# SSM readout and Toeplitz products issued over four 32-partition quarters of PSUM

**Trace summary.** The page is one execution under the profiler, slowest core; times in us unless marked ns, Lnnn a source line. Parts: engine busy times, 40 slices in busy tenths (PEclk is TensorE's granted clock), DMA queues, the critical chain, the costliest instruction groups (busy, mean ns, idle before and its releaser), DMA issues.

```text
span 588.2 us, 8825 instructions
## 1 busy us (share of the span) xinstructions
PE 555.7 (94%) x3502; PEld 450.6 (77%) x3502; DVE 358.7 (61%) x555; ACT 209.6 (36%) x328; POOL 53.9 (9%) x68
## 2 busy tenths in 40 slices
PE   5895999999999999998999969989999999999996
PEld 1223886566565677446999969979999999999996
DVE  5897684456554479995025897577545545454634
ACT  6616142202121110421076644355333444443323
POOL 0001111100000000115010673000000000000000
PEclk9898999979999999999999999989999999999998
DMA  8769876702229642225146964607465555456201
GB/s 304 300 211 370 327 232 214 225 9 71 72 83 101 102 125 90 72 71 173 43 141 217 337 216 165 215 1 261 169 214 154 203 180 176 170 186 206 79 0 71
DMA packets 65579, 96.46 MB, mean 164 GB/s; under 512 B 2305, under 2 KB 54289, under 8 KB 65297
## 3 DMA queue, kind: packets, MB, share of 16 engines
q1 hardware_dynamic: 60368, 78.84, 43.7%
q0 software_dynamic: 4608, 16.78, 8.1%
q10 hardware_dynamic: 576, 0.49, 0.5%
HBM read 94.56 MB, written 1.54 MB: 163 GB/s over the span
## 4 chain that ended last, share of the span: by engine, by line
PE 86%; DMA 4%; DVE 3%; ACT 3%; issue 1%; POOL 1%; SPq 1%; DVEq 0%; ACTq 0%; POOLq 0%
PE bank L1147 24%; PE bank L1225 14%; PE bank L1227 14%; PE bank L1226 14%; PE bank L1125 5%; DMA raw<-in_w_in 3%; PE bank L1170 2%; PE bank L1091 2%; PE bank L1078 2%; DMA xtok<-in_ctx 2%; PE bank L1157 1%; PE bank L1214 1%; PE bank L1212 1%; PE bank L1213 1%; PE bank L1201 1%
## 5 line engine op out<-in xcount | busy, mean ns | idle before, releaser
L630 DVE TENSOR_TENSOR w_lo<-raw,w_hi 128x1024 fp32r<-128x1024 f32 x92 | 111.7, 1249 | 85.2 <-ACT w_hi L512 85.1
L1147 PE MATMUL bank<-hT,raw 128*128 128x256 f32 x288 | 127.5, 612 | 0.0
L1225 PE MATMUL bank<-h_hi,w_hi 128*128 128x256 f32 x432 | 123.3, 286 | 2.8 <-DVE h_lo L633 2.8
L1226 PE MATMUL bank<-h_lo,w_hi 128*128 128x256 f32 x432 | 123.0, 285 | 0.0
L1227 PE MATMUL bank<-h_hi,w_lo 128*128 128x256 f32 x432 | 123.0, 285 | 0.0
L512 ACT CAST w_hi<-raw 128x1024 fp32r<-128x1024 f32 x92 | 94.6, 1048 | 58.0 <-PE bank L1227 58.0
L1147 PEld LDWEIGHTS bank<-hT,raw 128*128 128x128 f32 x288 | 59.2, 209 | 58.8 <-issue 57.5
L1225 PEld LDWEIGHTS bank<-h_hi,w_hi 128*128 128x128 f32 x432 | 82.4, 191 | 3.4 <-DVE h_lo L633 3.2
L1226 PEld LDWEIGHTS bank<-h_lo,w_hi 128*128 128x128 f32 x432 | 82.5, 191 | 0.0
L1227 PEld LDWEIGHTS bank<-h_hi,w_lo 128*128 128x128 f32 x432 | 82.5, 191 | 0.0
L1225 PE MATMUL bank<-a_hi,w_hi 128*128 128x256 f32 x176 | 50.2, 285 | 0.0
(11 more groups left out here) (186 smaller groups left out, 789.2 us busy)
## 6 DMA issues: line engine op xcount, KB each, us to landing
raw<-in_w_ff_in SPq DMA_DIRECT2D x22, 1024.0 KB, 5.0
raw<-in_w_in SPq DMA_DIRECT2D x16, 1024.0 KB, 6.0
piece<-in_w_mod POOLq DMA_DIRECT2D x32, 512.0 KB, 5.7
raw<-in_w_ff_out SPq DMA_DIRECT2D x11, 1024.0 KB, 4.8
piece<-in_w_mod SPq DMA_DIRECT2D x16, 512.0 KB, 5.6
raw<-in_w_glu SPq DMA_DIRECT2D x8, 512.0 KB, 3.8
raw<-in_w_o SPq DMA_DIRECT2D x4, 1024.0 KB, 8.1
xtok<-in_x SPq DMA_DIRECT2D x2, 1024.0 KB, 8.1
```

The costliest lines, as they stand in the source:

```text
L630: return v.tensor_tensor(o, a, b, op)
L1147: last = mm(o, wv[:, k, f * P:(f + 1) * P], rhs[:, k], start=k == 0, stop=k == k_n - 1)
L1225: mm(o, wh, xh, start=first, stop=False, skip_group_check=True)
L1226: mm(o, wh, xl, start=False, stop=False, skip_group_check=True)
```

**Timings so far.**

- median of 3 runs: 590.52 us (590.17 to 592.72)
- profiled execution, first to last instruction: 588.2 us
- granted clock of PE, mean: 0.976
- PE busy: 555.7 us (94%)
- DVE, ACT, POOL busy: 358.7, 209.6, 53.9 us
- L1091 (Toeplitz products): 128 pairs
- L1212, L1213, L1214 (readout): 64 pairs each

**Reference program.**

```python
z = h @ w_in + b_in                       # 1024 -> 4096
g_b, g_c, x_in, u, gate_a, gate_b = split(z)
y_a = (g_b * conv3(g_c * x_in)) @ w_out_a
# 32 groups of 16 channels; each drives a 64-dim complex diagonal state, two directions
a, bb = zoh(lam, log_dt, b)
s[n] = a * s[n-1] + bb @ u[n]             # from the final context state of the direction
y[n] = sum_over_directions(Re(c @ s[n])) + d_skip * u[n]
y_b = glu(gelu(y) @ w_glu)
x = x + g1 * ((sigmoid(gate_a) * y_a + sigmoid(gate_b) * y_b) @ w_o)
x = x + g2 * swiglu(norm(x)); return rmsnorm(x)
```

**Modification.** The readout's loop goes over gr (0 to 7) outside; inside it each of the three kinds of product is issued for gq = 0 to 3, so that four neighbouring products write four quarters. The Toeplitz products take two groups at once: weights of 32 columns, a moving operand of 256 columns (each group's rows against both groups' columns, of which the two diagonal blocks are used), written to quarter q of one bank (`h_bank`). A chunk is thus 4 products for 8. `r_rows` has the groups on 128 partitions, with the result of group e in column block e%2. ACT empties a chunk with one or two copies and stores the 8 groups with 8 DMAs. The diagonal for the skip term is a constant that POOL makes at the start (a memset and four selects), with `d_col` as scalar per partition. The waits on `h_evac` and on the store semaphores are renumbered.

```diff
-    r_rows = at("r_rows", 128, [H, 2, 8, 256])
+    r_rows = at("r_rows", 128, [P, 2, 2, 256])
-    d_diag = at("d_diag", 196.5, [H, 8, H])
+    diag = at("diag", 196.5, [P, 2, H])
-        return (4, 7) if c % 2 else (5, 6)
+        return 4 if c % 2 else 5
-        sp.dma_start(d_skip[:, :], t["d_pack"]).then_inc(pack_s, 16)
+        sp.dma_start(d_col[:, :], t["d_pack"]).then_inc(pack_s, 16)
-                sp.wait_ge(r_out_s[0], 32)
-                sp.wait_ge(r_out_s[1], 32)
+                sp.wait_ge(r_out_s[0], 16 * 16)
+                sp.wait_ge(r_out_s[1], 16 * 16)
+        pool.wait_ge(S["consts"], n_const)
+        g.memset(diag[:, :, :], 0.0).then_inc(S["diag_zeroed"], 1)
+        for q in range(4):
+            pool.wait_ge(S["diag_zeroed"], q + 1)
+            g.affine_select(out=diag[:, :, :], in_=diag[:, :, :], compare_op=ALU.not_equal, fill=1.0, base=-32 * q,
+                            pattern=[[-H, 2], [-1, H]], channel_multiplier=1).then_inc(S["diag_zeroed"], 1)
         def h_rows(c):
+            i, buf = c // 2, c // 2 % 2
             act.wait_ge(S["h_mm"], c + 1)
             if c % 2 == 0 and c >= 4:
-                act.wait_ge(r_out_s[c // 2 % 2], 16)
-            for b in range(2):
-                src = bank[h_banks(c)[b]][0:H, :].rearrange("h (g n) -> h g n", g=4)
-                dst = r_rows[:, c // 2 % 2, 4 * b:4 * b + 4, :]
...
+                act.wait_ge(r_out_s[buf], 16 * 8)
+            src = bank[h_bank(c)][:, 0:2 * P].rearrange("p (e n) -> p e n", e=2)
+            dst = r_rows[:, buf, :, :]
+            if c % 2 == 0:
+                copy(dst[:, :, 128:256], src).then_inc(S["h_evac"], 1)
+            else:
+                copy(dst[:, :, 16:128], src[:, :, 0:112])
+                copy(dst[:, :, 0:16], src[:, :, 112:128]).then_inc(S["h_evac"], 1)
+                act.wait_ge(S["r_added"], i + 1)
+                for e in range(8):
+                    act.dma_start(r_dram[8 * i + e, :, :], r_rows[H * e:H * e + H, buf, e % 2, 16:256]
+                                  ).then_inc(r_out_s[buf], 16)
         def r_add(i):
+            first = r_rows[:, i % 2, :, 128:144]
...
+            dve.wait_ge(S["h_evac"], 2 * i + 2)
+            tt(first, first, r_rows[:, i % 2, :, 0:16], AD).then_inc(S["dve_step"], 1)
+            dve.wait_ge(S["dve_step"], step())
+            stt(first, diag[:, :, :], d_col[:, i:i + 1], first, M, AD).then_inc(S["r_added"], 1)
             if c >= 2:
-                pe.wait_ge(S["h_evac"], 2 * c - 2)
-            for g in range(8):
-                dg = NG * (c % 2) + 8 * (c // 2) + g
-                last = mm(bank[h_banks(c)[g // 4]][0:H, (g % 4) * P:(g % 4 + 1) * P], par_b[:, 0, dg, :], c_pow[:, dg, :],
-                          start=True, stop=True)
+                pe.wait_ge(S["h_evac"], c - 1)
+            for q in range(4):
+                dg = NG * (c % 2) + 8 * (c // 2) + 2 * q
+                last = mm(bank[h_bank(c)][32 * q:32 * q + 32, 0:2 * P],
+                          par_b[:, 0, dg:dg + 2, :].rearrange("p g h -> p (g h)"),
+                          c_pow[:, dg:dg + 2, :].rearrange("p g n -> p (g n)"), start=True, stop=True)
             last.then_inc(S["h_mm"], 1)
-            for g in range(NG):
-                gq, gr = g // 8, g % 8
-                o = bank[5 + gr // 4][NC * gq:NC * gq + NC, (gr % 4) * P:(gr % 4 + 1) * P]
-                mm(o, u_pack[:, g, 0:NC], toep[:, g, :], start=True, stop=False)
-                mm(o, p_st[:, g, :], c_pow[:, g, :], start=False, stop=False)
-                last = mm(o, p_rev[:, g, :], c_pow[:, NG + g, :], start=False, stop=True)
+            for gr in range(8):
+                def group(gq):
+                    return 8 * gq + gr, bank[5 + gr // 4][NC * gq:NC * gq + NC, (gr % 4) * P:(gr % 4 + 1) * P]
+
+                for gq in range(4):
+                    g, o = group(gq)
+                    mm(o, u_pack[:, g, 0:NC], toep[:, g, :], start=True, stop=False)
+                for gq in range(4):
+                    g, o = group(gq)
+                    mm(o, p_st[:, g, :], c_pow[:, g, :], start=False, stop=False)
+                for gq in range(4):
+                    g, o = group(gq)
+                    last = mm(o, p_rev[:, g, :], c_pow[:, NG + g, :], start=False, stop=True)
             last.then_inc(S["y_mm"], 1)
```

More of the change, by code:

```diff
@@ L132, in build @@
     ident, ones, vecT = small("ident", P), small("ones", P), small("vecT", P)
-    csil, bu, d_skip = small("csil", 16), small("bu", NG), small("d_skip", NG, H)
+    csil, bu, d_col = small("csil", 16), small("bu", NG), small("d_col", 4)
     warm, sgn, halfpi, epsc = small("warm", 1), small("sgn", 1), small("halfpi", 1), small("epsc", 1)
@@ L158, in build @@
         "piece_used_pe piece_used_dve acc_ready mod2_mm mod2_ready g2_mm g2_ready "
-        "cpow_ready h_mm h_evac r_added u_mm u_rows u_T u_packed b_ready b_Tmm b_Tevac x_mm x_evac back_done rev_ready scan_done "
+        "diag_zeroed cpow_ready h_mm h_evac r_added u_mm u_rows u_T u_packed b_ready b_Tmm b_Tevac x_mm x_evac back_done rev_ready scan_done "
         "raw_used mm_done evac_act evac_dve ya_scaled y_mm y_evac s_T s_gelu s_hi_done s_ready "
@@ L224, in half_used, with h_bank @@
         return T_GLU + 2 * n + 2 if n < 8 else T_WO + n - 8 + 1
-    def h_banks(c):
-        return (4, 7) if c % 2 else (5, 6)
+    def h_bank(c):
+        return 4 if c % 2 else 5
     def mod_rest(m):
@@ L247, in unit_used @@
         return S["mm_done"], T_GATE + 2 * (q - U0_GATE) + 2
+    n_const = 6
     block = ctx.enter_context(nc.Block())
@@ L366, in _ @@
         g.memset(zeros[:, :], 0.0).then_inc(S["zeros_ready"], 1)
-    n_const = 6
     LR, LI, LD, DT, MAG, SN, CS, DEN, NR, FR, FI, T0, T1, T2, T3, T4, T5, T6 = range(18)
@@ L749, in r_add @@
         def r_add(i):
+            first = r_rows[:, i % 2, :, 128:144]
             dve.wait_ge(pack_s, 32)
[L751 to L754, removed]
+            dve.wait_ge(S["diag_zeroed"], 5)
+            dve.wait_ge(S["h_evac"], 2 * i + 2)
+            tt(first, first, r_rows[:, i % 2, :, 0:16], AD).then_inc(S["dve_step"], 1)
             dve.wait_ge(S["dve_step"], step())
[L756 to L759, removed]
+            stt(first, diag[:, :, :], d_col[:, i:i + 1], first, M, AD).then_inc(S["r_added"], 1)
         def b_chunk(n):
@@ L914, in _ @@
         dve.wait_ge(S["r_added"], 4)
-        dve.wait_ge(r_out_s[0], 32)
-        dve.wait_ge(r_out_s[1], 32)
+        dve.wait_ge(r_out_s[0], 16 * 16)
+        dve.wait_ge(r_out_s[1], 16 * 16)
         advance(X[:, :, NC + NC // 2 - 1:NC + NC // 2], last, p_st[:, :, 0:1], 4, 0, DG, 1).then_inc(S["dve_step"], 1)
@@ L1180, in _ @@
             if n == 2:
-                pe.wait_ge(S["h_evac"], 16)
+                pe.wait_ge(S["h_evac"], 8)
                 pe.wait_ge(S["u_rows"], 16)
@@ L1394 @@
         "bu_pack": np.tile(a["b_in"][0][C_U:C_U + DC].reshape(NG, H).T, (CH, 1)),
-        "d_pack": a["d_skip"][0].reshape(NG, H).T,
+        "d_pack": a["d_skip"][0].reshape(4, P).T,
     }
```

**Outcome.** New time over old: 0.961, so faster.

The changed kernel took 567.83 us (median; 566.96 to 569.25) for 590.35 before: 0.961 of the time, 95% interval 0.9585 to 0.9636. Forecast were 575.2 us with a range of 565.5 to 580.5; rival (a), four streams at full rate, had 567.0.

A forecast was written before the change was run, and what follows sets the result against it. PE was taken to bound the kernel (busy 94%, chain 86% PE). Readout 7.8 + Toeplitz products 7.5 = 15.3 us off the 588.2 span gives 572.9, plus 2.3 for the median: 575.2 us, range 565.5 to 580.5 (8 in 10).

The forecast's parts named there:

- rival (a): Readout and Toeplitz products: four streams at full rate, saving 14.7 + 8.8 = 23.5 us, 567.0 us; chance 0.22.
- Bound and path: PE busy 94%; Toeplitz products (12.54 us) and readout (19.90 us) on the path, so PE savings move the rest forward.
- Overlap in one bank and over four quarters: Both edited places: products in different quarters run side by side, though no row shows four quarters or one bank.
- (c): Both edited places: no overlap in one bank, 590 us; chance 0.08.
- (d): Both edited places: each change of quarter drains the array, +21 us, 611.5 us; chance 0.05, with ACT's issues.
- I take 0.063 as an issue rate: Both edited places: PE issues one pair per 0.063 us, read from the transposes, the shortest sustained row.
- so issuing decides: Readout: 192 pairs at 0.063 take 12.1 us against 5.2 at each quarter's own rate; 7.8 us saved.
- Toeplitz products: Groups of chunks: two-chunk groups 1.31 us for 3.60, three-chunk group 2.4 for 5.34; 7.5 us saved in sum.
- Its part for ACT: Three-chunk Toeplitz group: third chunk waits for ACT, 0.14 us signal, about 0.5 for two copies, 0.15 back.
- the clock as a possible loss: Readout: at half clock still issued in 0.063 steps; the gate tiles after it would lose 1 to 3 us.
- Rival (b): Both edited places: overlap only from product to product (blocking), saving 6.5 + 5.1 = 11.6 us, 578.9 us; chance 0.12.
- ACT's 32 stores: ACT after Toeplitz chunks: 32 DMA issues for 4, 2.3 us more per group, covered until one costs about 2 us.

The follow-up runs named there:

- the probe: Changed kernel with the 16 transposes replaced by 16 full-width fp32 products and 64 32-column products over four quarters; those 128 pairs took 1.88 us.
- e3_rev_early: Changed kernel with ACT's reversed copy p_rev made behind gate tile 4 instead of gate tile 5; 564.75 us, 3.1 below the changed kernel.

**Why the prediction was right on the overlap and wrong on its limit.**

- Bound and path: right. Both places lay on the path in full, and the stages behind them kept their length (296.2 us).
- Overlap in one bank and over four quarters: right; (c) and (d) did not happen.
- The rate: the step that failed is "I take 0.063 as an issue rate", and with it "so issuing decides"; each quarter's own rate decides. It came from transposes whose 128 weight columns were the cost; the prediction named that reading beside its own, had a 32-column load at 0.03 in the same rows, and chose the wrong one. Readout pairs run at 0.027, the probe's at 0.015. The readout took 8.04 us for the forecast 12.1, saving 11.9 for 7.8. The time lies outside the forecast's own 572 to 578; the wider range held it only because it was made to take in rival (a).
- Toeplitz products: 8.7 for 7.5, the same mis-sized term. Beside it the prediction has 8.8 at 0.03, with 0.52, 0.95 and 1.8 us for one, two and three chunks (0.61, 1.00 and 1.85 measured), but that is worked out wrongly: reckoned as it reckons at 0.063, with six issues ahead of quarter 3's first pair, 0.03 gives 0.61, 1.05 and 2.0, 8.4 us in all. Its part for ACT was too dear as well: 0.79 us between two chunks for 0.60 measured (71.35 to 71.95). Put right in both, it comes to 8.6.
- Rival (a) was the case. Its 5.2 us for the readout was approached only in e3_rev_early (5.5); in the changed kernel 1.3 us of low clock and 1.3 of standstill stood on top. The prediction had the clock as a possible loss, but behind the readout and at no cost within it; at 0.027 per pair it costs there too. The standstill it did not have. That (a)'s 567.0 nearly met 567.8 is in part luck: it owes 2.0 us of the profiled difference to work outside the edit.
- Rival (b)'s blocking does not exist below four waiting pairs.
- ACT's 32 stores cost more than the 0.31 to 0.35 us of the earlier trace rows: 0.44 median, up to 1.42, 5.5 us for the first eight. ACT's timeline in the changed kernel:
```profile
72.45 5.47 ACTq L427 DMA_DIRECT2D r_scratch<-r_rows  x8
77.97 3.11 ACT L445 COPY v_rows<-bank 64x256 f32<-64x256 f32 x8 [6.16 <-issue]
81.10 0.37 ACT L421 COPY r_rows<-bank 128x256 f32<-128x256 f32 x1
```
  They stayed covered: chunk 3 was out of its bank by 81.9, PE came for it at 93.5, and the mean issue of the first eight (0.68) was below the 2 us that the prediction gave as the limit. The 81.9 is the predicted number by luck: the stores began 2.5 us sooner than the predicted 75.0 and took 2.9 longer.
- POOL, DVE and SP: hidden, as forecast.

**What to carry to other kernels.**

Before taking a rate from the shortest instructions of a trace, find out which of their dimensions sets it; a probe with that dimension changed costs one run. Products with 32 output partitions belong in an order in which no quarter has more than a few pairs in a row: two in a row, or blocks of twelve over two quarters, run at the full rate of all four, twelve in a row at 1.4 times one quarter's (0.90 us for the 1.31 of one quarter alone). Once PE work shrinks fourfold, the wait ahead of it, the clock behind that wait and the instruction supply are next, and here a copy made one step sooner was worth 3 us.

**What the runs showed of the hardware.**

- Four products in four quarters of one PSUM bank, fp32, 128 rows: 0.027 us per pair, four times the rate of one quarter (0.109). With 2 moving columns, 0.015 at low clock.
- Three waiting pairs fit behind a busy quarter, and the fourth holds up the rest: a new quarter every 0.25, 0.90 and 4.81 us with 6, 12 and 48 pairs each.
- A standstill after 153 pairs and again 128 pairs later (256 instructions) in streams of 0.027 us per pair, ending 1.2 to 1.5 us behind the end of a 16 KB fetch of instructions in all seven cases of 0.4 us or more.
- The granted clock was 0.50 in 2.5 to 3.4 us of the readout, at or shortly behind the end of a wait of 1.76 us, in nine of eleven profiled executions, and in none of three without the wait.
